# The second mixer's projection from rounded halves, and bias pieces made behind the token tiles of the output projection

**Trace summary.** One profiled execution on the slowest core, in us unless ns is written; L12 is line 12 of the kernel. 1 busy time (PEld: TensorE's weight loads), 2 busy tenths in 40 slices (PEclk: granted clock), 3 DMA queues, 4 the chain that ended last, 5 costly groups with the idle time before them and its releaser, 6 DMA issues.

```text
span 1566.9 us, 19946 instructions
## 1 busy us (share of the span) xinstructions
PE 1506.8 (96%) x6799; PEld 1192.3 (76%) x6800; DVE 1292.6 (82%) x1185; ACT 997.1 (64%) x884; POOL 243.5 (16%) x136
## 2 busy tenths in 40 slices
PE   7999988999689999999999999999999999999997
PEld 4478875458568888888888888888888888888886
DVE  2578045653779999999999999999999999999995
ACT  3524243431557776777777777777777777777774
POOL 0024441200271111111000111111100001110001
PEclk9999999999699999999999999999999999999999
DMA  7112222111799999999999999999999999999994
GB/s 268 54 54 85 90 108 84 54 64 41 262 341 350 376 374 377 375 371 372 369 369 378 385 379 380 379 363 362 371 380 376 380 379 380 368 369 366 367 369 135
DMA packets 99685, 458.44 MB, mean 293 GB/s; under 512 B 15692, under 2 KB 18400, under 8 KB 66794
## 3 DMA queue, kind: packets, MB, share of 16 engines
q1 hardware_dynamic: 89034, 439.13, 72.0%
q0 software_dynamic: 10624, 18.95, 5.1%
HBM read 451.82 MB, written 23.51 MB: 303 GB/s over the span
## 4 chain that ended last, share of the span: by engine, by line
PE 68%; DMA 2%; DVE 2%; issue 1%; ACT 1%; POOL 0%; SPq 0%; ACTq 0%; POOLq 0%
PE bank L1619 22%; PE bank L1621 21%; PE bank L1620 21%; PE bank L1600 3%; DMA ring<-in_w_exp 2%; DVE wl L1469 1%; PE bank L1607 1%; DMA out_y<-y,slot_tab 1%; ACT wh L1374 0%; PE bank L1593 0%; DVE pick L1458 0%; POOL out_y L1247 0%; DVE rows_sb_r L1469 0%; DVE xl L1475 0%; SPq L1297 0%
## 5 line engine op out<-in xcount | busy, mean ns | idle before, releaser
L1469 DVE TENSOR_TENSOR wl<-ring,wh 128x2048 fp32r<-128x2048 f32 x256 | 578.6, 2288 | 39.4 <-ACT wh L1374 38.9
L1374 ACT ACTIVATE wh<-ring 128x2048 fp32r<-128x2048 f32 x252 | 475.7, 1916 | 45.0 <-DMA ring<-in_w_exp 37.4
L1619 PE MATMUL bank<-wh,xh 128*128 128x512 f32 x760 | 300.6, 395 | 1.9 <-DVE xl L1475 1.9
L1621 PE MATMUL bank<-wh,xl 128*128 128x512 f32 x760 | 297.0, 391 | 0.0
L1620 PE MATMUL bank<-wl,xh 128*128 128x512 f32 x760 | 296.3, 390 | 0.0
L1469 DVE TENSOR_TENSOR rows_sb_r<-ring,x_sb_r 128x2048 fp32r<-128x2048 f32 x128 | 287.6, 2287 | 3.4 <-ACT x_sb_r L1374 3.1
L1374 ACT ACTIVATE x_sb_r<-ring 128x2048 fp32r<-128x2048 f32 x128 | 240.8, 1913 | 26.3 <-DMA ring<-in_w_exp 25.8
L1236 POOL DMA_INDIRECT xg<-xn_rows,slot_tab x29 | 57.9, 1998 | 736.5 <-PE bank L1600 710.2
L1619 PEld LDWEIGHTS bank<-wh,xh 128*128 128x128 f32 x760 | 143.0, 188 | 38.2 <-issue 9.2
L1621 PEld LDWEIGHTS bank<-wh,xl 128*128 128x128 f32 x760 | 142.9, 188 | 30.6
L1620 PEld LDWEIGHTS bank<-wl,xh 128*128 128x128 f32 x760 | 143.2, 188 | 29.0
(11 more groups left out here) (289 smaller groups left out, 2282.0 us busy)
## 6 DMA issues: line engine op xcount, KB each, us to landing
ring<-in_w_exp SPq DMA_DIRECT2D x384, 1024.0 KB, 9.4
ring<-in_w_in SPq DMA_DIRECT2D x6, 2048.0 KB, 8.2
x_sb<-in_x SPq DMA_DIRECT2D x8, 512.0 KB, 4.2
ring<-in_w_out SPq DMA_DIRECT2D x2, 2048.0 KB, 8.7
ring<-in_w_proj_a SPq DMA_DIRECT2D x1, 2048.0 KB, 7.8
ring<-in_w_proj_b SPq DMA_DIRECT2D x1, 2048.0 KB, 7.6
xn_rows<-rows_sb SPq DMA_DIRECT2D x4, 512.0 KB, 2.6
out_y<-x_sb SPq DMA_DIRECT2D x4, 512.0 KB, 12.8
```

The costliest lines, as they stand in the source:

```text
L1374: act.activation(high(w), ring[:, q, :], ACT.Copy).then_inc(wh_set, 1)
L1469: dve.tensor_tensor(low(w), ring[:, q, :], high(w).bitcast(F32), ALU.subtract).then_inc(wl_set, 1)
L1619: pe.matmul(bank, a_high, high(w)[:, cols], start=start, stop=False)
L1621: return pe.matmul(bank, a_low, high(w)[:, cols], start=False, stop=stop)
```

**Old kernel.**

- median of 3 runs: 1568.51 us (1566.82 to 1569.3)
- the profiled execution: 1568.49 us, span 1566.9 us
- TensorE's granted clock, mean: 0.983
- PE busy: 1506.8 us (96%)
- DVE busy: 1292.6 us (82%)
- ACT busy: 997.1 us (64%)
- POOL busy: 243.5 us (16%)
- chain that ended last, by engine: PE 68%, DMA 2%, DVE 2%

**Reference program.**

```python
h  = rms_norm(x) @ w_in
y_a = gmlp_mixer(...)                  # mixer A
y_b = dsa_mixer(q, kv, ..., w_uv)      # mixer B: sparse attention, then w_uv; 512 wide
merged = sigmoid(g_a) * (y_a @ w_proj_a) + sigmoid(g_b) * (y_b @ w_proj_b)
x = x + merged @ w_out
x = x + moe(rms_norm(x), w_router, b_router, w_exp1, b_exp1, w_exp2, b_exp2)
```

**Modification.** The product with `w_proj_b` is made by `three`. ScalarE makes the high halves of its weights in the attention stage, behind the second and third half block, into `early_w`; GpSimd makes the low halves in place, ahead of its last two subtractions for `w_out`. The operand `ybT` gets a high half from ScalarE, as before a copy out of PSUM, and a low half from VectorE. As `early_w` also holds the bias rows, these are loaded behind the projection, and the three pieces are made behind the first, second and third token tile of the output projection; they are stored behind the first three tiles' rows.

```diff
+        wpb_high = early_w_high[:, :, :].rearrange("p a (b n) -> p (a b) n", b=2)
+        wpb_low = ring_low[:, 4:6, :].rearrange("p a (b n) -> p (a b) n", b=2)
+        ybT_high, ybT_low = v_sb_r, xnT_high
...
@@ sync
             sp.dma_start(wout[:, 4:8, :], wo_rows[:, 4:8, :]).then_inc(out_w_rest, 16)
-            for part in range(3):
-                sp.dma_start(bfull[32 * part:32 * part + 32, 0:2 * DE], b_exp1).then_inc(vecs_loaded, 16)
-                sp.dma_start(bfull[32 * part:32 * part + 32, 2 * DE:2 * DE + D], b_exp2).then_inc(vecs_loaded, 16)
...
             sp.wait_ge(pb_ready, KD)
             for j in (4, 5):
                 sp.dma_start(ring[:, j, :], w_exp1[0, j * P:(j + 1) * P, :]).then_inc(landed[j], 16)
+            for part in range(3):
+                sp.dma_start(bfull[32 * part:32 * part + 32, 0:2 * DE], b_exp1).then_inc(vecs_loaded, 16)
+                sp.dma_start(bfull[32 * part:32 * part + 32, 2 * DE:2 * DE + D], b_exp2).then_inc(vecs_loaded, 16)
+            rows = xn2_rows.rearrange("(t p) d -> p t d", p=P)
+            for t in range(NT - 1):
+                sp.wait_ge(r_scaled, t + 1)
+                sp.dma_start(rows[:, t, :], rows_sb[:, t, :]).then_inc(rows_stored, 16)
             sp.wait_ge(bias_piece, 3)
             for part in range(3):
                 sp.dma_start(bias_pieces[:, :, part, :],
...
-            rows = xn2_rows.rearrange("(t p) d -> p t d", p=P)
-            for t in range(NT - 1):
-                sp.wait_ge(r_scaled, t + 1)
-                sp.dma_start(rows[:, t, :], rows_sb[:, t, :]).then_inc(rows_stored, 16)
...
@@ gpsimd
-            for q in range(4):
-                pool.wait_ge(high_set, 15 + q)
-                if q == 2:
+            for i, (q, high) in enumerate(((0, out_high[0]), (1, out_high[1]), (4, early_w_high[:, 0, :]),
+                                           (5, early_w_high[:, 1, :]), (2, out_high[2]), (3, out_high[3]))):
+                pool.wait_ge(high_set, 15 + i)
+                if i == 2:
                     pool.wait_ge(norm_set, 4 * len(HALVES))
-                pool.tensor_tensor(ring_low[:, q, :], ring[:, q, :], out_high[q].bitcast(F32), ALU.subtract
+                pool.tensor_tensor(ring_low[:, q, :], ring[:, q, :], high.bitcast(F32), ALU.subtract
                                    ).then_inc(low_set, 1)
...
@@ scalar
                 if i >= 1:
                     copy_outputs(act, i - 1)
+                if i in (1, 2):
+                    act.wait_ge(pa_ready, KD)
+                    act.wait_ge(pb_loaded, 16)
+                    act.activation(early_w_high[:, i - 1, :], ring[:, 3 + i, :], ACT.Copy).then_inc(high_set, 1)
...
-                act.activation(ybT[:, j, :], banks[j][:, :], ACT.Copy).then_inc(yb_taken, 1)
+                act.activation(ybT_high[:, j, :], banks[j][:, :], ACT.Copy).then_inc(yb_taken, 1)
...
                 act.activation(merged_high[:, c, :], gaT[:, c, :], ACT.Copy).then_inc(act_high_set, 1)
-                if c in (0, 3, 6):
-                    take_piece(c // 3)
...
                 act.activation(r_ss[:, t:t + 1], r_ss[:, t:t + 1], ACT.Sqrt).then_inc(r_root, 1)
+                if t < 3:
+                    take_piece(t)
...
@@ vector
+            for j in range(4):
+                dve.wait_ge(yb_taken, j + 1)
+                dve.tensor_tensor(ybT_low[:, j, :], banks[j][:, :], ybT_high[:, j, :].bitcast(F32), ALU.subtract
+                                  ).then_inc(act_low_set, 1)
...
                 if c:
                     merged_lower(c - 1)
-                if c in (2, 5):
-                    leave_piece((c + 1) // 3)
             merged_lower(KD - 1)
             for j in range(2 * NT):
                 t, n = j // 2, j % 2
+                if j in (3, 5):
+                    leave_piece(j // 2)
                 dve.wait_ge(x2_ready, j + 1)
...
@@ tensor
-            pe.wait_ge(yb_taken, 4)
+            pe.wait_ge(low_set, 18)
             for c in range(KD):
                 if c >= 4:
                     pe.wait_ge(merged, c - 3)
-                product(banks[4 + c % 4][:, :], [(wpb[:, k, c * P:(c + 1) * P], ybT[:, k, :]) for k in range(G)]
-                        ).then_inc(pb_ready, 1)
+                for k in range(G):
+                    if c == 0:
+                        pe.wait_ge(act_low_set, G + k + 1)
+                    last = three(banks[4 + c % 4][:, :], wpb_high[:, k, c * P:(c + 1) * P],
+                                 wpb_low[:, k, c * P:(c + 1) * P], ybT_high[:, k, :], ybT_low[:, k, :],
+                                 k == 0, k == G - 1)
+                last.then_inc(pb_ready, 1)
...
-                        pe.wait_ge(low_set, 15 + q)
-                        pe.wait_ge(act_low_set, G + k + 1)
+                        pe.wait_ge(low_set, 15 + q if q < 2 else 17 + q)
+                        pe.wait_ge(act_low_set, 2 * G + k + 1)
```

**Outcome.** The edit hardly moved the run time (-0.4%).

After the change the kernel takes 1561.39 us (median of 5 runs, 1561.01 to 1563.01), against 1567.21 us before (5 runs, 1566.82 to 1569.3). The ratio is 0.996, with a 95% interval of 0.9949 to 0.9971: the kernel is faster by 0.4%, that is 6.3 us by the ratio, and 4.5 to 8.0 us by its interval; the medians lie 5.8 us apart.

A forecast was written before the change was run, and what follows sets the result against it. The prediction took TensorE to bound the kernel where the change acts. Its terms, 5.8 us for the products and 0.7 us for the start, sum to 6.5 us of 1568.5; it predicted 1562.1 us, range 1560.0 to 1564.8.

The forecast's parts named there:

- The products: Second mixer's projection on TensorE: 96 products of rounded halves take 21.9 us in place of 27.70, 5.8 us less.
- The start: Second mixer's projection starts about 0.7 us earlier, its first three column groups not waiting for ScalarE's last copy.
- The added work: Beside the path: GpSimd's low weights ready at about 309.4 us, ScalarE's copies 1.9 us each, VectorE's pieces 3.41 in 4.02.
- The strongest rival of the forecast: Output projection's token tiles: late bias rows put pieces in the chain, giving back 12.3 us, near 1574 us; slower: 0.03.
- The rest of the kernel: Behind the output projection: all later work hangs on its end and moves forward whole, by the 6.5 us sum.

**Why the prediction was right, and where a detail of it was not.**

The kernel became 0.4% faster, 1567.21 to 1561.39 us, because TensorE makes the second mixer's projection in 21.78 us instead of 27.54, from its first product to the output projection's. With the old float32 products alone put back and all else as changed, the kernel took 1568.33 us, 0.9998 of the time before (0.9988 to 1.0007), and the products 27.6 us. The forecast was 1562.1 us, from 5.8 us for the products and 0.7 us for an earlier start. It counted from 1568.5 us, the median of three runs, where all five give 1567.21; so what compares is the gain, 6.5 us forecast against 6.3 by the ratio and 5.8 by the medians. (Its sum comes to 1562.0; the last 0.1 us has no term.)

- **The products.** The forecast priced 96 products of rounded halves by the output projection's, 0.228 us each, at 21.9 us. The trace has 21.8 us. A price read from the same instruction with the same tile sizes, one stage on, held to 0.1 us. The Trainium skill, "FP8 and Floating Point Precision", section "TensorE Precision Notes", says that a true float32 product takes four passes through the array. The trace comes near it: 27.6 / 32 = 0.863 us is 3.8 times 0.227 us. Three rounded products took 3 x 0.227 = 0.68 us, a fifth less than one of float32.
- **The start.** The projection was forecast to begin 0.7 us earlier, as the first three of its four column groups no longer wait for ScalarE's last copy; measured 0.94: from the first product with `w_uv` to the first of the projection it was 7.89 us before and 6.95 us after. The reason given was partly wrong. It spoke of 36 products that cover VectorE's last subtraction. The blocks are the outer loop, so only the 9 products of the first block's first three column groups do, from 314.60 to 316.66 us in the trace. They suffice: the fourth subtraction ended at 316.12 us. With one wait for all four low halves the stage started 1.7 us later and ended 1.7 us later, in the trace of a single run; in the time of the kernel no run shows the start's share.
- **The added work.** ScalarE's copies, GpSimd's subtractions and VectorE's bias pieces were forecast to lie beside the path. They do: ScalarE had 1.08 and 0.71 us left behind its two copies, GpSimd was ready 4.8 us ahead, VectorE had 0.68 and 0.71 us left behind its turns. The strongest rival of the forecast was that the bias rows, now loaded behind the projection, land late and put the pieces into the chain of the token tiles. That didn't happen: they had landed by 348.5 us, and ScalarE began the first piece at 350.76 us, right behind its square root. The margin was 2.2 us.
- **What the forecast left unsaid: the stage had no room left for the pieces.** They moved because their rows share a buffer with the new high halves. Moved alone they gain nothing (1567.63 us, ratio 1.0002, 0.9992 to 1.0011). But with instructions of about their sizes back in the stage beside the short products, TensorE waited 2.5 us for low halves of `merged` from VectorE, the last of them held up by ScalarE's stand-in, ran at the lower clock level behind that, and the kernel took 1565.49 us: of the 6.3 us gained only 2.7 were left, by the ratios. VectorE's work on the blocks and the pieces was the same as before, 8 x 2.05 + 2 x 3.33 = 23.1 us, but the products came down from 27.54 us to 21.78, below it. The forecast gave VectorE idle time beside the projection, and before the change it had 4.5 us between its blocks; that is less than the 5.8 us that the products lost.
- **The rest of the kernel.** All that follows moved forward with the stage, as forecast: the stage from the first `w_uv` product to the output projection shrank by 5.8 + 0.94 = 6.7 us. In the profiled pair everything before the stage was 0.5 us later after the change, and the first instruction behind the mixers came 6.24 us earlier (403.37 to 397.13 us). The spans differ by 7.2 us; the last microsecond lies in the experts and wasn't traced to a cause; the gain by the ratio, 4.5 to 8.0 us, holds 6.2 us without it.

**What to carry to other kernels.**

A float32 product on the path of TensorE is worth splitting when the halves can be made on engines that wait: here three products cost 0.68 us against 0.863, and the gain of the stage, 6.7 us in the trace, passed on to all that follows. When a stage's bounding engine becomes faster, add up what each other engine does within the new length of the stage: work that was free before may have to move, and the gaps it moves to have to be measured (here 3.41 us into 4.02). Wait for each part of an operand where it is first used, not for all of it at the stage's start; that alone was worth 1.7 us here, by the trace.

**What the runs showed of the hardware that was not expected.**

One VectorE instruction of the changed kernel took longer than its like. These are lines of VectorE's timeline in the stage:

```profile
317.54 0.69 DVE L817 TENSOR_TENSOR rows_sb<-rows_sb,bank 128x512 f32<-128x512 f32 x1 [1.42 <-PE bank L929]
318.26 1.17 DVE L818 TENSOR_TENSOR gaT<-gaT,rows_sb 128x512 f32<-128x512 f32 x1
...
320.99 0.69 DVE L818 TENSOR_TENSOR gaT<-gaT,rows_sb 128x512 f32<-128x512 f32 x1
```

The addition at 318.26 us reads two operands in SBUF and took 1.17 us, 0.48 us more than the next one of its kind. GpSimd's last subtraction, from 314.26 us for 4.62, ran until 318.88. The multiplication at 317.54 us, which reads one operand in PSUM, took 0.69 us beside the same subtraction. The Trainium skill, "SBUF — State Buffer", section "SBUF: two separate sides", has VectorE and GpSimd share a pair of ports by an exclusive lock, and names a VectorE instruction with two SBUF inputs beside a GpSimd one that reads SBUF. The traces agree. The addition ended 0.55 us behind GpSimd's end, and it was nearly as short as its like where it began behind that end: with one wait for all four low halves GpSimd's last subtraction ended at 318.13 us, and the same addition took 0.76 us.

```profile
319.30 0.76 DVE L818 TENSOR_TENSOR gaT<-gaT,rows_sb 128x512 f32<-128x512 f32 x1
```

It cost nothing here, as VectorE waited for TensorE again before its next block (0.83 us).

The second point is the price of short waits, from the kernel with stand-ins for the pieces back in the stage: waits of 0.42, 0.99 and 1.11 us on TensorE, between 339.48 and 343.86 us, were followed by products 0.42 us apart instead of 0.23, at a granted clock of 0.57 over 4 us, a mean of 1.2 and 2.4 GHz. So waits of 2.5 us cost about 4 us there: 2.5 + 1.6 by the trace, 3.6 by the ratios.
